# Sums and masks over two key blocks at once, eight exponential tiles, and key rotation in two products, in a decoder layer on eight cores

## The chip, the cores and the metric

The kernel runs on the 8 cores of one Trainium2 chip. Each core works on its own quarter of the queries of one of two sequences; the cores don't exchange data. The metric is the device time in microseconds of the slowest core. Engines are named as in the profile: PE (TensorE), ACT (ScalarE), DVE (VectorE), POOL (GpSimd), SP (SyncE, which issues DMAs).

## The reference

One layer of a hybrid decoder over x of shape (2, 8192, 1024). A combined input projection feeds two mixers. The first is latent attention with four heads: queries from a rank of 256, keys and values from a rank of 128, a rotary part of 64 dimensions shared by the heads, normalised queries and keys, causal softmax over 8,192 keys. The second is a short gated convolution. Their gated and normalised outputs go through one output projection into the residual; then a gate (sigmoid of a projection) scales a projected per-layer input.

```python
q = rms_norm(q, g_q); k = rms_norm(k, g_k)
k = concatenate([k[..., :128], apply_rope(k[..., 128:], cos, sin)])   # t1*cos - t2*sin, t2*cos + t1*sin
s = einsum('bqhd,bkhd->bhqk', qb, k) / sqrt(192)
s = where(k_pos <= q_pos, s, NEG_INF)
o = einsum('bhqk,bkhd->bqhd', softmax(s), v)
x = x + concatenate([y_attn, y_conv]) @ w_o
return x + sigmoid(rms_norm(x, g_pl) @ w_plg) * (p @ w_pl)
```

## The kernel before

**Stages.** A core first projects its own 2,048 queries in four windows of 512 (kinds `xs`, `za`, `cq`, `q`, `cv`, `cn` in the code). Then it makes the keys and values of all 8,192 positions in 16 groups of 512 (`kv`, 22 steps a group), with tables of angles for four groups at a time (`trk`). Attention runs beside the groups as soon as the first ones are there. Then comes the output stage per window: output projection (`wo`), normalisation (`rn`), gate and per-layer input (`pg`).

**Attention.** It goes by window m (0 to 3), head (0 to 3) and key block of 128 keys (16m + 16 blocks). A tile is one key block against 512 queries, scores transposed: keys on partitions. Its steps are `s` (PE, lines 942 and 944: two matmuls into one of three PSUM banks), `e` (ACT, line 1187: exponential into a bf16 tile `pt`), `k` (POOL, line 1578, shown in the profile at its helper's line 1510: multiplication by a mask of 128 columns, only for the last 16 blocks of a head) and `v`. `v` holds two instructions: on PE the product with the values (line 952), on DVE the running sum of the exponentials (line 1474, in the profile at its helper's line 1237; the first two blocks of a head are copies, line 1471). Even and odd blocks have a running sum each, so a head has two f32 tiles `racc` of 512 columns; two heads' worth exist. At the head's end PE sums them over partitions (line 958) and `oe` and `yn` scale, gate and normalise the head's output (`yo`, then `sza`). The last 16 blocks of a head come in fours that see 512, 384, 256 and 128 columns of the queries. `NPT` = 6 tiles `pt` are used in turn; the exponential of tile b waits for product and sum of tile b - 6.

**Order.** Every engine runs its instructions in the order of one list, which a planner writes out ahead (`plan`, `Course.run`). It keeps a clock for each engine and a cost for each step (`WORK`, and `work` for `s`, `e`, `v`), and always takes the step that can start first; a flow's `yields` is a handicap in us (0.3 for the attention flows and key groups, 1.0 for the angle tables, none for outputs). The start of a step with work on several engines is the earlier one:

```python
return (min(max(ready, self.clock[e]) for e in used) if used else ready), ready
```

So a step `v`, which has PE and DVE work, is placed by the clock of whichever of the two is less far on. `needed` names what a step has to follow; it has an entry for each wait that the programs below issue.

**Keys.** In a group, POOL multiplies the rotary part of the keys by its gain (step 5, `krg`), by the row's scale (step 7), by cosine and sine (steps 8 and 9: two instructions each of 128 elements, `ra` and `rb`), subtracts and adds (step 11, `krd`) and copies (step 12). POOL also issues the loads of x for the key groups (`xk`), and the loads of the output stage's weights and of `pT`. SP loads the residual `x1` of a window once the window before it is finished, and stores the outputs.

**Memory.** Regions are reused by stage: `KcT`, `KrT` and `Vp` lie where the first stage had its scratch; `n1` is the integer scratch of the angle tables 1 to 3; `pT` holds the per-layer input of the output stage.

## Time and profile before

| | us |
|---|---|
| median of 3 runs | 1033.7 |
| runs | 1033.5, 1033.7, 1091.4 |
| profiled execution: time | 1032.8 |
| profiled execution: span of the slowest core (core 7) | 1031.2 |
| spans of the eight cores | 1025.2 to 1031.2 |
| PE busy | 893.0 (87%) |
| DVE busy | 768.0 (74%) |
| ACT busy | 734.6 (71%) |
| POOL busy | 261.9 (25%) |

Busy time is the time in which at least one instruction of the engine is running, so that instructions that overlap count once; the mean of one instruction is given beside it and can be longer than the pitch at which they follow each other. The ends of matmuls are modelled: one that stands alone counts for longer than its columns take in a row of many. "Idle before" is idle time of the engine just ahead of an instruction, with the one that released it. The granted clock is a share of 2.4 GHz. The program's own time is 1.6 us longer than the span.

### The profile page before, as it was taken

The numbers are of one execution on the slowest core, as the hardware profiler recorded it, in microseconds if no ns is written. First come the engines' busy times: TensorE is split into PE (matmuls) and PEld (weight loads), VectorE is DVE, ScalarE is ACT, GpSimd is POOL, SyncE is SP. The second block draws the span as 40 slices with busy tenths as digits, with TensorE's granted clock in tenths as the row PEclk, the third lists the DMA queues.
The fourth block names the chain that finished last, engine by engine and source line by source line (L and its number), as shares of the span: only waits on it lengthen the run. The fifth ranks groups of instructions, "written<-read, shape, count | busy, mean of one in ns | idle before, by whom it ended". The sixth has DMA issues, their size and how long they took to land.

```text
span 1031.2 us, 21725 instructions; the slowest of 8 cores (1025.2 to 1031.2 us)
## 1 busy us (share of the span) xinstructions
PE 893.0 (87%) x5260; PEld 468.7 (45%) x5260; DVE 768.0 (74%) x1274; ACT 734.6 (71%) x1380; POOL 261.9 (25%) x443
## 2 busy tenths in 40 slices
PE   0788978898867898889879999999999999999977
PEld 0245635464546555444535554443444444444323
DVE  0779674656866887898969688998869769769635
ACT  2275773755765778888778788899778868768635
POOL 3000000000076683556524252430404003003100
PEclk9999998999989899999989899999999999999988
DMA  9972012006174432202250000290000140140142
GB/s 210 187 146 61 1 33 52 1 1 95 29 124 79 65 64 43 43 1 42 43 123 3 1 2 2 39 157 1 1 2 1 62 113 2 54 121 2 51 123 82
DMA packets 16391, 58.35 MB, mean 57 GB/s; under 512 B 2448, under 2 KB 2576, under 8 KB 13328
## 3 DMA queue, kind: packets, MB, share of 16 engines
q0 software_dynamic: 5328, 29.13, 18.0%
q1 hardware_dynamic: 10944, 27.83, 8.8%
q8 instruction: 50, 0.82, 0.3%
q14 instruction: 69, 0.57, 0.2%
HBM read 77.70 MB, written 8.39 MB: 83 GB/s over the span
## 4 chain that ended last, share of the span: by engine, by line
PE 56%; issue 11%; ACT 11%; DVE 11%; DMA 5%; POOL 3%; SPq 1%; ACTq 1%; DVEq 1%; POOLq 0%
PE bk L942 8%; PE bk L795 8%; PE bk L952 8%; PE bk L944 8%; ACT pt L1187 5%; PE bk L806 4%; PE bk L981 3%; DMA x<-x_resT 3%; PE bk L1000 3%; PE bk L900 3%; PE bk L958 3%; POOL pt L1510 3%; DVE racc L1237 2%; PE bk L901 2%; DMA idf<-ident 2%
## 5 line engine op out<-in xcount | busy, mean ns | idle before, releaser
L1187 ACT ACTIVATE pt<-bk,rstdk 128x512 bf16<-128x512 f32 (+3 forms) x640 | 369.1, 626 | 62.1 <-PE bk L944 36.3
L1237 DVE TENSOR_TENSOR racc<-racc,pt 128x512 f32<-128x512 f32 (+3 forms) x608 | 376.4, 673 | 41.4 <-ACT pt L1187 20.8
L942 PE MATMUL bk<-QpT,KcT 128*128 128x512 bf16 (+3 forms) x640 | 224.5, 354 | 14.8 <-ACT pt L1187 11.8
L1510 POOL TENSOR_TENSOR pt<-pt,maskb 128x128 bf16<-128x128 bf16 x256 | 154.7, 628 | 315.8 <-ACT pt L1187 315.1
L952 PE MATMUL bk<-pt,Vp 128*128 128x512 bf16 (+3 forms) x640 | 211.5, 350 | 16.2 <-POOL pt L1510 14.9
L944 PE MATMUL bk<-QrT,KrT 128*128 128x512 bf16 (+3 forms) x640 | 224.5, 354 | 0.0
L942 PEld LDWEIGHTS bk<-QpT,KcT 128*128 128x128 bf16 x640 | 62.9, 98 | 95.3 <-issue 51.9
L952 PEld LDWEIGHTS bk<-pt,Vp 128*128 128x128 bf16 x640 | 62.1, 98 | 96.1 <-issue 48.1
L900 PE MATMUL bk<-w_kv,xk 128*128 128x192 bf16 x512 | 79.3, 252 | 4.8 <-ACT cst L1138 2.7
L944 PEld LDWEIGHTS bk<-QrT,KrT 128*128 128x128 bf16 x640 | 63.3, 99 | 42.6 <-issue 0.7
L1513 POOL DMA_DIRECT2D xk<-x_kvT x16 | 9.9, 622 | 267.8 <-PE bk L795 221.7
L901 PE MATMUL bk<-xk 128*128 128x128 bf16 x512 | 77.9, 224 | 0.0
L1000 PE MATMUL bk<-x1b,s_w_plg 128*128 128x512 bf16 x256 | 63.0, 386 | 2.6 <-DVE x1b L1240 2.4
L900 PEld LDWEIGHTS bk<-w_kv,xk 128*128 128x128 bf16 x512 | 51.3, 100 | 9.5 <-issue 6.7
L901 PEld LDWEIGHTS bk<-xk 128*128 128x128 bf16 x512 | 51.3, 100 | 2.5 <-issue 0.3
L1221 ACT ACTIVATE x1b<-x 128x512 bf16<-128x512 f32 x32 | 19.8, 628 | 35.5 <-DVE x L1237 35.5
L806 PE MATMUL bk<-xh,wo_cc 128*128 128x260 bf16 x256 | 37.6, 288 | 6.7 <-DVE xh L1240 6.4
L1237 DVE TENSOR_TENSOR x<-bk,x 128x512 f32<-128x512 f32 x32 | 21.3, 687 | 28.4 <-DMA x<-x_resT 15.2
L1000 PEld LDWEIGHTS bk<-x1b,s_w_plg 128*128 128x128 bf16 x256 | 25.3, 99 | 35.4 <-issue 7.2
L1376 DVE SCALAR_TENSOR_TENSOR uu<-prod,cpp,uu 128x512 f32<-128x512 f32 x32 | 23.9, 747 | 22.3 <-ACT uu L1111 21.5
L1026 ACT ACTIVATE ez<-bk 128x512 f32<-128x512 f32 x32 | 19.1, 596 | 28.6 <-PE bk L795 25.6
L1237 DVE TENSOR_TENSOR eg<-bk,eg 128x512 f32<-128x512 f32 x32 | 22.1, 690 | 22.1 <-PE bk L1011 12.9
(171 smaller groups left out, 1420.8 us busy)
## 6 DMA issues: line engine op xcount, KB each, us to landing
xk<-x_kvT POOLq DMA_DIRECT2D x16, 1024.0 KB, 11.0
xo<-x_ownT SPq DMA_DIRECT2D x32, 260.0 KB, 4.0
x<-x_resT SPq DMA_DIRECT2D x4, 2048.0 KB, 11.5
outT<-outst SPq DMA_DIRECT2D x32, 256.0 KB, 2.0
s_w_o<-w_o POOLq DMA_DIRECT2D x1, 2048.0 KB, 16.6
s_w_plg<-w_plg POOLq DMA_DIRECT2D x1, 2048.0 KB, 29.2
posq_i<-pos_own SPq DMA_DIRECT2D x1, 1024.0 KB, 11.2
wo_za<-w_za POOLq DMA_DIRECT2D x2, 512.0 KB, 30.5
```

What stands on the lines that cost most here:

```text
L795: ins = pe.matmul(view, lhsT=w[:, c, col:col + 128], rhs=xhs[m % 2][:, c, :].rearrange("p (s t) -> p s t", s=4)[:, :, 2:130], start=c == 0 ...
L806: ins = pe.matmul(view, lhsT=w[:, c, col:col + 128], rhs=xhs[m % 2][:, c, 260 * tp:260 * tp + 260], start=c == 0, stop=c == 7)
L900: pe.matmul(kv, lhsT=xc, rhs=w_kv[:, c, :], start=c == 0, stop=c == 7)
L901: ins = pe.matmul(gram, lhsT=xc, rhs=xc, start=c == 0, stop=c == 7)
L942: pe.matmul(ps[:, c0:512], lhsT=KcT[:, kb * 128:(kb + 1) * 128], rhs=QpT[a][:, h, c0:512], start=True, stop=False)
L944: pe.matmul(ps[:, c0:512], lhsT=KrT[:, kb * 128:(kb + 1) * 128], rhs=QrT[a][:, h, c0:512], start=False, stop=True).then_inc(*sig("s", a, b))
L952: pe.matmul(bank("OT", a, h)[:, c0:512], lhsT=Vp[:, kb, :], rhs=pt[b % NPT][:, c0:512], start=kb == 0, stop=kb == key_blocks(a) - 1).then_ ...
L958: ins = pe.matmul(bank("rs", a, b)[:, :], lhsT=ones_f[:], rhs=racc[2 * (b % 2) + i][:], start=i == 0, stop=i == 1)
L1000: ins = pe.matmul(bank("pg", a, b)[:, :], lhsT=w_plg[:, c, 128 * b:128 * b + 128], rhs=x1b[:, c, :], start=c == 0, stop=c == 7)
L1187: act.activation(out=pt[b % NPT][:, c0:512], in_=bank("S", a, b)[:, c0:512], func=AF.Exp, scale=rstdk[:, kb, h:h + 1], bias=0.0).then_inc( ...
L1237: return dve.tensor_tensor(out=out_, in0=a, in1=b, op=op)
L1510: return pool.tensor_tensor(out=out_, in0=a, in1=b, op=op)
```

## The change

- The four f32 running sums become two tiles of two rows (`racc[h % 2]`, even and odd blocks), and the `pt` tiles one tensor with `NPT` = 8 rows. DVE adds (or, for the head's first two blocks, copies) two neighbouring blocks in one instruction. This is a step and a flow of its own, `r`, placed once every two tiles; `v` holds only PE's product.
- POOL masks two neighbouring blocks in one instruction; it waits for the exponential of the second. PE's products of both blocks wait for that mask. The exponential of tile b waits for the product of tile b - 8 and the pair's sum that holds it.
- Cosine and sine products of the keys are one instruction of 256 elements each. `rb` is now laid out with the halves in place, so the subtraction and addition read the other half of it.
- The planner's costs follow: `k` 0.75 for a pair (0.6 for one before), `r` 0.17 + 1.06n, steps 8 and 9 of a key group 0.8 on POOL (1.3 before).
- To make room, `n1` moves onto the last quarter of `Vp` and `pT` onto the first angle table. The second angle table therefore waits for the last own projections.

```diff
-NPT = 6
+NPT = 8
...
-               {ACT: 0.9, DVE: 0.69, POOL: 0.8}, {ACT: 0.2, DVE: 1.0}, {ACT: 0.2, POOL: 0.8}, {DVE: 0.35, POOL: 1.3},
-               {ACT: 0.2, POOL: 1.3}, {ACT: 0.2}, {DVE: 0.9, POOL: 1.4}, {PE: 0.25, POOL: 0.55}, {ACT: 0.55},
+               {ACT: 0.9, DVE: 0.69, POOL: 0.8}, {ACT: 0.2, DVE: 1.0}, {ACT: 0.2, POOL: 0.8}, {DVE: 0.35, POOL: 0.8},
+               {ACT: 0.2, POOL: 0.8}, {ACT: 0.2}, {DVE: 0.9, POOL: 1.4}, {PE: 0.25, POOL: 0.55}, {ACT: 0.55},
...
-        "s": [{}], "e": [{}], "k": [{POOL: 0.6}], "v": [{}]}
+        "s": [{}], "e": [{}], "k": [{POOL: 0.75}], "v": [{}], "r": [{}]}
...
-    return {"s": {PE: 0.44 * n}, "e": {ACT: 0.26 + 0.43 * n}, "v": {PE: 0.22 * n, DVE: 0.17 + 0.53 * n}}[kind]
+    return {"s": {PE: 0.44 * n}, "e": {ACT: 0.26 + 0.43 * n}, "v": {PE: 0.22 * n}, "r": {DVE: 0.17 + 1.06 * n}}[kind]
...
         if m == 1:
-            after((("kvs", 0, 0), 0))
+            after((("kvs", 0, 0), 0), *[last(x) for x in (("q", 3, 3), ("za", 3, 3), ("cv", 3, 3), ("cn", 3, 0))])
...
         if was >= 0:
-            after((("v", window_of(was), was), 0))
+            after((("v", window_of(was), was), 0), (("r", window_of(was), was - was % 2), 0))
     elif kind == "k":
-        after((("e", m, b), 0))
+        after((("e", m, b + 1), 0))
     elif kind == "v":
-        after((("k" if block_of(m, b) >= 16 * m else "e", m, b), 0))
+        after((("k", m, b - b % 2) if block_of(m, b) >= 16 * m else ("e", m, b), 0))
+    elif kind == "r":
+        after((("k", m, b) if block_of(m, b) >= 16 * m else ("e", m, b + 1), 0))
...
-                 Flow([("k", m, it) for m, it in tiles if block_of(m, it) >= 16 * m], 1),
+                 Flow([("k", m, it) for m, it in tiles if block_of(m, it) >= 16 * m and it % 2 == 0], 1),
+                 Flow([("r", m, it) for m, it in tiles if it % 2 == 0], 1, 0.3),
                  Flow([("v", m, it) for m, it in tiles], 1, 0.3)]
...
-    pt = [A("pt%d" % i, [128, 512], BF16) for i in range(NPT)]
-    racc = [A("racc%d" % i, [128, 512], F32) for i in range(4)]
+    pt = A("pt", [128, NPT, 512], BF16)
+    racc = [A("racc%d" % i, [128, 2, 512], F32) for i in range(2)]
...
+    end = pos[0]
+    pos[0] = kreg + 32768 + 12288
     n1 = A("n1", [128, 1024], I32)
+    pos[0] = end
...
+    end = pos[0]
+    pos[0] = trig_reg
     pT = A("pT", [128, 2, 512], BF16)
+    pos[0] = end
...
-                act.wait_ge(*on("racc", ma, was))
+                act.wait_ge(*on("racc", ma, was - was % 2))
...
-            elif kind == "v":
+            elif kind == "r":
                 h, kb = head_of(a, b), block_of(a, b)
                 c0 = c0_of(a, kb)
-                rc, ptb = racc[2 * (h % 2) + kb % 2], pt[b % NPT]
-                dve.wait_ge(*on("pm" if kb >= 16 * a else "pt", a, b))
-                if kb < 2:
-                    if kb == 0 and (a or h >= 2):
+                sums, two = racc[h % 2], pt[:, b % NPT:b % NPT + 2, c0:512]
+                if kb >= 16 * a:
+                    dve.wait_ge(*on("pm", a, b))
+                else:
+                    dve.wait_ge(*on("pt", a, b + 1))
+                if kb == 0:
+                    if a or h >= 2:
                         dve.wait_ge(*on("rs", *((a, h - 2) if h >= 2 else (a - 1, h + 2))))
-                    dve.tensor_copy(out=rc[:], in_=ptb[:]).then_inc(*sig("racc", a, b))
+                    dve.tensor_copy(out=sums[:], in_=two).then_inc(*sig("racc", a, b))
                 else:
                     dve.wait_ge(*on("racc", a, b - 2))
-                    tt(rc[:, c0:512], rc[:, c0:512], ptb[:, c0:512], ALU.add).then_inc(*sig("racc", a, b))
+                    tt(sums[:, :, c0:512], sums[:, :, c0:512], two, ALU.add).then_inc(*sig("racc", a, b))
...
-                    tt(ra[:, :, 0:32], krg[:, :, 0:32], cK, ALU.mult)
-                    tt(ra[:, :, 32:64], krg[:, :, 32:64], cK, ALU.mult)
+                    tt(halves(ra), halves(krg), bc(cK, 2, 2), ALU.mult)
                 elif st == 9:
-                    tt(rb[:, :, 0:32], krg[:, :, 32:64], sK, ALU.mult)
-                    tt(rb[:, :, 32:64], krg[:, :, 0:32], sK, ALU.mult).then_inc(*sig("krb", a))
+                    tt(halves(rb), halves(krg), bc(sK, 2, 2), ALU.mult).then_inc(*sig("krb", a))
...
-                pool.wait_ge(*on("pt", a, b))
-                edge = pt[b % NPT][:, c0:c0 + 128]
-                tt(edge, edge, maskb[:, (c0 // 128 % 2) * 4 + r % 4, :], ALU.mult).then_inc(*sig("pm", a, b))
+                pool.wait_ge(*on("pt", a, b + 1))
+                edge = pt[:, b % NPT:b % NPT + 2, c0:c0 + 128]
+                mask = (c0 // 128 % 2) * 4 + r % 4
+                tt(edge, edge, maskb[:, mask:mask + 2, :], ALU.mult).then_inc(*sig("pm", a, b))
```

## Rows read from the trace of the kernel before

**Rows 1.** The page, part 1: busy us, share of the span, instructions.

```profile
PE 893.0 (87%) x5260; PEld 468.7 (45%) x5260; DVE 768.0 (74%) x1274; ACT 734.6 (71%) x1380; POOL 261.9 (25%) x443
```

**Rows 2.** Windows by stage: stretch, length, busy us (instructions) per engine, clock, DMA.

```profile
0.00:280.00 280.00, 220.19 (x1257) 124.49 (x1258) 177.48 (x276) 161.82 (x301) 9.67 (x23) 0.95 0.37 75
280.00:740.00 460.00, 406.69 (x2807) 227.45 (x2804) 379.36 (x666) 369.01 (x735) 217.85 (x369) 0.95 0.28 47
740.00:957.00 217.00, 206.23 (x959) 92.19 (x959) 172.53 (x276) 164.57 (x278) 33.81 (x50) 1.00 0.14 42
957.00:1031.00 74.00, 59.93 (x242) 24.52 (x241) 38.61 (x60) 39.20 (x67) 0.59 (x1) 0.90 0.27 89
```

**Rows 3.** The page, part 4: the chain that ended last, by engine.

```profile
PE 56%; issue 11%; ACT 11%; DVE 11%; DMA 5%; POOL 3%; SPq 1%; ACTq 1%; DVEq 1%; POOLq 0%
```

**Rows 4.** The same chain in order of time: start us, us, what.

```profile
803.96 1.73 PE bk L1000 x8
...
984.37 11.63 DMA x<-x_resT
```

**Rows 5.** Windows of a plain and two masked stretches (PE, PEld, DVE, ACT, POOL).

```profile
770.00:786.00 16.00, 16.00 (x76) 7.25 (x74) 16.00 (x27) 16.00 (x26) 0.00 (x0) 1.00 0.00 1
...
649.00:659.50 10.50, 9.06 (x53) 4.17 (x50) 10.00 (x16) 8.80 (x19) 10.36 (x16) 1.00 0.00 2
681.70:692.10 10.40, 9.04 (x52) 4.09 (x51) 9.37 (x16) 8.71 (x18) 10.14 (x16) 1.00 0.95 158
```

**Rows 6.** Timeline of DVE in window 3: start, us, what, idle before.

```profile
762.05 1.41 DVE L1240 SCALAR_TENSOR_TENSOR x1b<-x,cpp,rb 128x512 bf16<-128x512 f32 x2 [0.40 <-ACT rb L1022]
763.38 25.01 DVE L1237 TENSOR_TENSOR racc<-racc,pt 128x512 f32<-128x512 f32 x40
...
796.34 0.91 DVE L1240 SCALAR_TENSOR_TENSOR x1b<-x,cpp,rb 128x512 bf16<-128x512 f32 x1
```

**Rows 7.** Timeline of POOL, 566 to 660 us.

```profile
566.44 0.61 POOL L1510 TENSOR_TENSOR krg<-krg,rsx 128x256 f32<-128x256 f32 x1 [0.61 <-ACT rsx L1022]
...
568.64 0.86 POOL L1510 TENSOR_TENSOR rb<-krg,trig 128x128 f32<-128x128 f32 x2
571.33 1.69 POOL L1510 TENSOR_TENSOR pt<-pt,maskb 128x128 bf16<-128x128 bf16 x4 [1.83 <-ACT pt L1187]
...
649.05 10.44 POOL L1510 TENSOR_TENSOR pt<-pt,maskb 128x128 bf16<-128x128 bf16 x16 [23.67 <-ACT pt L1187]
```

**Rows 8.** Tiles racc and trig: duration ns minimum, median, maximum.

```profile
L1237 DVE TENSOR_TENSOR racc<-racc,pt x608: 274/683/1623, 306.9 to 957.0; 128x512 f32<-128x512 f32 x104, 128x384 f32<-128x384 f32 x16, 128x256 f32<-128x256 f32 x16, 128x128 f32<-128x128 f32 x16
...
L1237 DVE TENSOR_TENSOR trig<-trig,n x4: 1215/1254/1360, 91.6 to 495.1; 128x1024 f32<-128x1024 f32 x4
```

**Rows 9.** DVE's groups by form, 649.0 to 660.6 us: busy us, mean ns, idle.

```profile
L1237 DVE TENSOR_TENSOR racc<-racc,pt 128x384 f32<-128x384 f32 x4 | 2.9, 778 | 0.0
L1237 DVE TENSOR_TENSOR racc<-racc,pt 128x256 f32<-128x256 f32 x4 | 2.3, 644 | 0.0
```

**Rows 10.** Timeline of DVE at three other places.

```profile
278.44 0.68 DVE L1237 TENSOR_TENSOR sza<-bk,ez 128x512 bf16<-128x512 f32 x1
279.04 0.68 DVE L1237 TENSOR_TENSOR trig<-posf,invf 128x512 f32<-128x512 f32 x1
...
613.65 1.21 DVE L1237 TENSOR_TENSOR racc<-racc,pt 128x512 f32<-128x512 f32 x1
...
972.01 0.75 DVE L1240 SCALAR_TENSOR_TENSOR sza<-yo,cpp,ry 128x512 bf16<-128x512 f32 x1
```

**Rows 11.** Waits over the whole span: us in total, times, longest us.

```profile
ACT pt L1187 <- PE bk L944: 36.3, 62, 4.1
...
PE bk L942 <- ACT pt L1187: 11.8, 24, 2.5
...
ACT pt L1187 <- PE bk L952: 10.8, 17, 1.6
...
ACT pt L1187 <- DVE racc L1237: 10.5, 22, 1.1
```

More of the change, by code:

```diff
@@ L151, in work @@
     kind, m, it = item
[L152 removed]
+    if kind not in ("s", "e", "v", "r"):
         return WORK[kind][st]
     n = (512 - c0_of(m, block_of(m, it))) / 512.0
[L155 removed]
+    return {"s": {PE: 0.44 * n}, "e": {ACT: 0.26 + 0.43 * n}, "v": {PE: 0.22 * n}, "r": {DVE: 0.17 + 1.06 * n}}[kind]
 TAKES = {("uk", 0): lambda a, b: [("uk", a, b)],
@@ L378, in needed @@
         if was >= 0:
-            after((("v", window_of(was), was), 0))
+            after((("v", window_of(was), was), 0), (("r", window_of(was), was - was % 2), 0))
     elif kind == "k":
-        after((("e", m, b), 0))
+        after((("e", m, b + 1), 0))
     elif kind == "v":
-        after((("k" if block_of(m, b) >= 16 * m else "e", m, b), 0))
+        after((("k", m, b - b % 2) if block_of(m, b) >= 16 * m else ("e", m, b), 0))
+    elif kind == "r":
+        after((("k", m, b) if block_of(m, b) >= 16 * m else ("e", m, b + 1), 0))
         h = head_of(m, b)
         if block_of(m, b) == 0:
-            after((("oe", m, h - 2), 0) if h >= 2 else (("oe", m - 1, h + 2), 0))
+            after((("oe", m, h - 2), RS) if h >= 2 else (("oe", m - 1, h + 2), RS))
     elif kind == "oe" and st == 0:
-        after((("v", m, tile_no(m, b, key_blocks(m) - 1)), 0))
+        after((("v", m, tile_no(m, b, key_blocks(m) - 1)), 0), (("r", m, tile_no(m, b, key_blocks(m) - 2)), 0))
     elif kind == "oe" and st == 3 and b == 0:
@@ L412, in __init__ @@
         self.todo, self.live, self.yields, self.banks, self.now = list(items), live, yields, banks, []
+RS = 0
 LAG = 0.2
@@ L618, in build_once @@
     w_kv = A("w_kv", [128, 8, 192], BF16)
+    trig_reg = pos[0]
     trig0 = A("trig0", [128, 2, 16, 32], F32)
@@ L950, in tensor_program @@
                     evacuated(pe, "OT", a, h)
-                pe.wait_ge(*on("pm" if kb >= 16 * a else "pt", a, b))
-                pe.matmul(bank("OT", a, h)[:, c0:512], lhsT=Vp[:, kb, :], rhs=pt[b % NPT][:, c0:512], start=kb == 0,
+                if kb >= 16 * a:
+                    pe.wait_ge(*on("pm", a, b - b % 2))
+                else:
+                    pe.wait_ge(*on("pt", a, b))
+                pe.matmul(bank("OT", a, h)[:, c0:512], lhsT=Vp[:, kb, :], rhs=pt[:, b % NPT, c0:512], start=kb == 0,
                           stop=kb == key_blocks(a) - 1).then_inc(*sig("pv", a, b))
@@ L955, in tensor_program @@
                 evacuated(pe, "rs", a, b)
-                pe.wait_ge(*on("racc", a, tile_no(a, b, key_blocks(a) - 1)))
+                pe.wait_ge(*on("racc", a, tile_no(a, b, key_blocks(a) - 2)))
                 for i in range(2):
-                    ins = pe.matmul(bank("rs", a, b)[:, :], lhsT=ones_f[:], rhs=racc[2 * (b % 2) + i][:],
+                    ins = pe.matmul(bank("rs", a, b)[:, :], lhsT=ones_f[:], rhs=racc[b % 2][:, i, :],
                                     start=i == 0, stop=i == 1)
@@ L1185, in scalar_program @@
                     act.wait_ge(*on("pv", ma, was))
-                    act.wait_ge(*on("racc", ma, was))
-                act.activation(out=pt[b % NPT][:, c0:512], in_=bank("S", a, b)[:, c0:512], func=AF.Exp,
+                    act.wait_ge(*on("racc", ma, was - was % 2))
+                act.activation(out=pt[:, b % NPT, c0:512], in_=bank("S", a, b)[:, c0:512], func=AF.Exp,
                                scale=rstdk[:, kb, h:h + 1], bias=0.0).then_inc(*sig("pt", a, b))
@@ L1510, in tt, with halves @@
             return pool.tensor_tensor(out=out_, in0=a, in1=b, op=op)
+        def halves(t):
+            return t[:].rearrange("p s (a b) -> p s a b", a=2)
         def load_xk(G):
@@ L1565, in gpsimd_program @@
                         pool.wait_ge(*on("trk", a - 1))
-                    tt(krd[:, :, 0:32], ra[:, :, 0:32], rb[:, :, 0:32], ALU.subtract)
-                    tt(krd[:, :, 32:64], ra[:, :, 32:64], rb[:, :, 32:64], ALU.add).then_inc(*sig("krh", a))
+                    tt(krd[:, :, 0:32], ra[:, :, 0:32], rb[:, :, 32:64], ALU.subtract)
+                    tt(krd[:, :, 32:64], ra[:, :, 32:64], rb[:, :, 0:32], ALU.add).then_inc(*sig("krh", a))
                 elif st == 12:
```

3 lines of the change are left out of this document (2 added, 1 removed).

## The prediction

> **What bounds the kernel now.** I read the page's busy shares first [rows 1]: PE 87% of a span of 1031.2 us, DVE 74%, ACT 71%, POOL 25%. That says PE, but it is a mean over stages, so I cut the span at the places where the work changes [rows 2]. Up to 280 us the core makes its own projections; no instruction of the change lies there. From 280 to 740 us key groups are made beside the attention of windows 0 to 2: PE is busy 406.7 of 460 us, DVE 379.4. From 740 to 957 us window 3 runs beside the output stage: PE 206.2 of 217, at full granted clock. The last 74 us are output stage alone, PE 59.9. The chain of waits agrees: PE is 56% of it, ACT and DVE 11% each [rows 3].
>
> Then I read what an attention tile costs where nothing else runs. In a plain stretch PE is never idle, busy 16.00 us of 16.00 [rows 5]; eight matmuls of 512 columns back to back hold the chain for 1.73 us [rows 4], 0.216 each, so a tile's three take 0.65 us. DVE added 40 tiles in 25.01 us [rows 6], 0.625 each, and just keeps up. **Plain stretches are PE's.** In the masked part of a head it is different. POOL multiplies 16 masks, and they take 10.44 us, 0.65 each [rows 7], though PE's share is small: 16 masked tiles have 5,120 columns against 8,192 of 16 whole ones, which take 16 x 0.65 = 10.4 us, so an estimate of 6.5 us of PE. PE's busy figure there (9.0 of 10.4 us [rows 5]) holds the modelled ends of matmuls that stand alone. ACT is busy 8.7 to 8.8. So in a masked stretch DVE and POOL set the pace, and I ask why. One mask takes 0.42 us (four in 1.69 us where DVE is quiet [rows 7]), a 512-element sum 0.683 us (median [rows 8]); yet in the masked stretch a sum of 384 elements takes 0.778 us and one of 256 0.644 [rows 9]. **They wait for each other**: what the mask adds to the sum is 2.9 / 4 - 0.49 = 0.23 us, where 0.49 is the pitch without POOL, 0.625 less 128 elements at 1.05 ns (a 1,024-element tensor_tensor takes 1.22 us at least [rows 8], 0.537 more than one of 512).
>
> There are 16 such stretches (four windows, four heads); in seven of them nearly nothing but attention runs on PE, the others have key groups in between.
>
> **The change, part by part.**
> 1. Sums of two blocks (320 instead of 640). Duration per pair from [rows 8]: 1.22 instead of 2 x 0.683, 0.15 us less. But neighbouring sums overlap: pitch 0.625 against 0.683, so a pair takes 1.16 instead of 1.25 us, 0.09 less. By the pitch of the rows 320 pairs give 29 us of DVE time. Of the 320 pairs 192 are plain. Their 17 us of DVE lie beside PE, which is busy all the time [rows 5]: worth 0 in pure stretches. Where key groups run, DVE is busy 82% and a little comes through. Bounds 0 and -6 us; I take -3, as DVE waits there mostly for others.
> 2. Masks of two blocks (128 instead of 256), masked sums. No row has a POOL multiplication of 2 x 128 bf16. From below: 0.60 us, the 256-element product of krg in fp32 [rows 7] (0.61 in the row shown); two masks are 0.84. What counts is what it adds to the sum beside it: at least 0.23 (as one mask now), at most 0.52 (a 256-element krg product made the sum beside it 1.21 us instead of 0.69 [rows 10]). I take 0.46, twice one mask, as it is nearest to the row of the same number of elements. The four sizes of pair without POOL: 1.16, 0.89, 0.62, 0.36, mean 0.76; with 0.46 that is 1.22 us a pair, 9.8 us for eight against 10.4. With 0.52 it is 10.2; with 0.23 it would be 7.9 and ACT's 8.8 would bound. So 0.7 us a stretch, at most 1.6, at least 0. The waits it adds: a mask now waits for the second exponential, 0.65 us later; behind it POOL has key products and xk loads, and POOL is busy 218 of 460 us there [rows 2], so 0. The pair's sum waits on DVE for the same, with only other sums and key steps behind it, which a pair done in one go repays. Seven stretches in full 4.9, nine at about a third 2.1 to 3: **-8 us** (0 to -26).
> 3. Order on DVE. Before, product and sum of a tile are one step, which the planner puts in line at the earlier of PE's and DVE's clock (`begin` takes the min). DVE-only steps of others then queue behind sums that PE's idle clock pulled in: of eight x1b products two run at 762 us, forty sums follow, and the next x1b comes at 796.34 us [rows 6], so the gate projection starts at 804.0 [rows 4]. With sums as steps of their own ("r"), x1b goes ahead of them, the projection could start some 30 us earlier, and the third one (24 us of span, now after attention at 962 us) fits inside attention. Its PE work, 80 matmuls or 17 us, only moves. What it wins is the idle it fills before 957 us (10.8 us), what it costs is the cover that it now gives to the end of the last head: from the head's last sum to its last sza product it is 957 to 973 us [rows 10], and less the sums over partitions and the 4 matmuls of yn PE would be idle for some 10 us. The x_resT load of 11.63 us [rows 4] before the last output block would be early, but its cover (64 matmuls of w_o, 14 us) is gone with it. Net 0 there, bounds -14 (PE's idle after 957) and +10. The key groups' DVE steps get the same help between 280 and 740 us, where PE idles 53 us: -3. Together -3.
> 4. Eight tiles instead of six. The exponential waits for product and sum of eight tiles before; a pair is only free as a whole, so one tile of slack is won. ACT's waits for sums and products are 10.5 and 10.8 us, PE's for ACT's tiles 11.8 [rows 11]. Bounds 0 and -10, I take -3.
> 5. Rotary products on POOL: two instructions of 256 for four of 128, per group 4 x 0.43 = 1.7 to 2 x 0.61 = 1.2 us [rows 7], 8 us over 16 groups, off the path except before krd. I take -1 (0 to -4). No DMA is added or removed. n1 moves over the end of Vp, so the second angle table waits for the last own products. Its first step now starts at 279.04 us, right behind the last sza product on the same DVE queue [rows 10]: 0. pT moves to the old angle table, which is free by then: 0.
>
> **Sum.** -3 -8 -3 -3 -1 = -18 us against the profiled execution's 1032.8 us: 1014.8. The median of the runs is 0.9 above that execution, so 1015.7; I say **1016**.
>
> **Rivals.**
> (a) The gain of DVE time reaches PE fully, as the order was what starved it. For: the 34 us hole before 796 us, 53 us of PE idle between 280 and 740. Against: PE's work is the same, and window 3 has only 10.8 us of PE idle. Half of masked (13), 12 of the 53, 6 from window 3: 1033.7 - 31 = 1003.
> (b) Nothing to speak of: masks and sums take turns on one port, so joining them saves fixed costs only, and the plain part is PE's. The row for it is the 0.23 us a mask adds to each sum [rows 9]. At 0.52 a pair, eight pairs take 10.2 us and 16 stretches give -3: 1031. 
> (c) Slower. A mask pair needs both exponentials and then waits behind a sum of up to 1.22 us; the planner gives it 0.75 us, and PE's queue holds the scores of later tiles behind the product that waits for it, so ACT starves for scores (it already waits 36.3 us for them [rows 11]). From a pair pitch of 1.30 us (two of today's) this loses; at 1.50, 128 pairs lose 26 us, and the 10 us of the other parts don't come either, as an ACT without scores delays the plain tiles behind: 1060. Against: today's masks already take 0.68 in a stretch where the planner has 0.6, and PE has 4 us to spare.
> (d) The planner's greedy order shifts elsewhere, either way, by some 20 us; no row can tell.
>
> **Chances.** Forecast 0.43 (1007 to 1025), (a) 0.20, (b) 0.24, (c) 0.07, (d) 0.06. Two per cent is about what a measurement of this kernel can tell from no change: under 1013.0 or over 1054.4 us. Faster takes all of (a), a third of the forecast's range and a third of (d): 0.37. Slower is (c) and a share of (d): 0.09. The range leaves out (c) and the ends of (a): 996 to 1037.
>
> **What would show it.** Step 1: 208 racc sums of 128x1024 with about 1.22 us, and plain stretches in which PE is still never idle. Step 2: eight masks per stretch in 9.8 us, POOL's mask 0.6 alone and over 1 us beside a sum; 7.9 would say that they don't share. Step 3: x1b products in one block, gate projections from about 770 us, and PE idle after the last head. Step 4: fewer than 10 us of ACT waiting for sums. I am wrong if plain stretches change their pace, or if PE's idle between 280 and 740 us grows.

## The result

The changed kernel takes **1025.2 us** (median of four runs, 1024.0 to 1025.6) against 1033.6 for the kernel before in the same session (1032.6 its fastest). The ratio is 0.992 with a 95% interval of 0.991 to 0.993, so 8.4 us or 0.8% are won: clear of chance, within 2%, and less than half of the 18 us forecast. Below, a time in us for a difference between two variants is the difference of their ratios to the kernel before, times 1033.6; each ratio is good to some 1.5 us, where nothing else is said. In some executions of three kernels (all six of all_two, three of six of js6, most of load3) one to four cores had a granted clock near 0.93, the others near 0.95, and their spans are some 8 to 17 us longer; there the cores without it are compared too.

The page of the profile after: busy us by engine (part 1) and the chain of waits by engine (part 4), beside [rows 1] and [rows 3].

```profile
PE 887.1 (87%) x5260; PEld 471.5 (46%) x5260; DVE 742.2 (73%) x954; ACT 730.4 (71%) x1380; POOL 228.1 (22%) x283
...
PE 61%; DVE 13%; issue 9%; ACT 9%; DMA 4%; POOL 2%; SPq 1%; DVEq 0%; ACTq 0%; POOLq 0%
```

DVE and POOL have 320 and 160 instructions fewer and are 25.8 and 33.8 us less busy; the span fell by 9.0 us, from 1031.2 to 1022.2. So most of the saved engine time is not span. The window from 280 to 740 us after (busy us and instructions of PE, PEld, DVE, ACT, POOL, then clock, DMA share, GB/s) stands against [rows 2]:

```profile
280.00:740.00 460.00, 407.55 (x2864) 233.24 (x2862) 368.37 (x452) 375.13 (x750) 192.41 (x233) 0.96 0.22 39
```

PE is idle for 52.4 us in it, as before (53.3), but does 57 matmuls more. A cut by the work is clearer: from the key groups' start (273 us; this stretch is called the mixed part below) to the end of window 2, from there to the end of window 3, and the tail. Windows of the kernel before, then of the one after:

```profile
273.00:693.20 420.20, 371.06 (x2704) 215.70 (x2703) 344.37 (x610) 331.02 (x672) 206.89 (x353) 0.95 0.30 50
693.20:957.10 263.90, 248.93 (x1156) 110.59 (x1155) 214.51 (x344) 206.53 (x348) 44.77 (x66) 1.00 0.12 37
957.10:1031.19 74.09, 59.86 (x241) 24.52 (x241) 38.51 (x59) 39.20 (x67) 0.59 (x1) 0.89 0.27 89
```

```profile
273.00:679.20 406.20, 359.39 (x2678) 214.48 (x2676) 325.23 (x414) 326.96 (x665) 179.78 (x219) 0.96 0.22 40
679.20:944.90 265.70, 250.74 (x1188) 113.30 (x1188) 207.78 (x218) 208.06 (x358) 38.10 (x41) 0.99 0.23 54
944.90:1022.16 77.26, 61.37 (x242) 24.56 (x241) 39.75 (x62) 38.85 (x67) 0.59 (x1) 0.86 0.26 85
```

The mixed part is 14.0 us shorter, window 3 is 1.8 us and the tail 3.2 us longer. A part of the 14.0 is only moved: the mixed part holds 26 matmuls fewer and window 3 holds 32 more, since the transposed keys of the last group (`KrT`) are written at 698 us, inside window 3, where they were at 643 us before. The tail's matmul count is the same; its granted clock is 0.86 for 0.89, by which 60 us of PE's work take some 2 us more (an estimate from the two clocks).

### The profile page after: what moved, and what is told of

Its sections match the earlier page's. It is cut to its first block, busy times and chain, and to the rows that moved or that the text cites. A ratio compares the mean times of both kernels' runs of the same rounds, so it can differ in the third digit from the quotient of the medians.

```text
span 1022.2 us, 20489 instructions; the slowest of 8 cores (1018.5 to 1022.2 us)
## 1 busy us (share of the span) xinstructions
PE 887.1 (87%) x5260; PEld 471.5 (46%) x5260; DVE 742.2 (73%) x954; ACT 730.4 (71%) x1380; POOL 228.1 (22%) x283
## 4 chain that ended last, share of the span: by engine, by line
PE 61%; DVE 13%; issue 9%; ACT 9%; DMA 4%; POOL 2%; SPq 1%; DVEq 0%; ACTq 0%; POOLq 0%
PE bk L953 8%; PE bk L806 8%; PE bk L955 8%; PE bk L966 8%; PE bk L817 5%; DVE racc L1251 5%; PE bk L911 4%; PE bk L995 4%; PE bk L1014 4%; ACT pt L1201 3%; PE bk L912 2%; POOL pt L1527 2%; DMA x<-x_resT 2%; PE bk L972 2%; DMA idf<-ident 2%
## 5 line engine op out<-in xcount | busy, mean ns | idle before, releaser
L1201 ACT ACTIVATE pt<-bk,rstdk 128x512 bf16<-128x512 f32 (+3 forms) x640 | 366.6, 627 | 53.8 <-PE bk L955 26.1
L1251 DVE TENSOR_TENSOR racc<-racc,pt 128x1024 f32<-128x1024 f32 (+3 forms) x304 | 344.4, 1133 | 68.4 <-POOL pt L1527 30.1
L953 PE MATMUL bk<-QpT,KcT 128*128 128x512 bf16 (+3 forms) x640 | 221.5, 351 | 13.7 <-ACT pt L1201 10.0
L955 PE MATMUL bk<-QrT,KrT 128*128 128x512 bf16 (+3 forms) x640 | 222.1, 351 | 0.0
L966 PE MATMUL bk<-pt,Vp 128*128 128x512 bf16 (+3 forms) x640 | 192.6, 350 | 18.3 <-POOL pt L1527 17.8
L1527 POOL TENSOR_TENSOR pt<-pt,maskb 128x256 bf16<-128x256 bf16 x128 | 127.3, 1006 | 309.8 <-ACT pt L1201 309.4
L912 PE MATMUL bk<-xk 128*128 128x128 bf16 x512 | 80.0, 226 | 0.0
L1040 ACT ACTIVATE ez<-bk 128x512 f32<-128x512 f32 x32 | 19.1, 596 | 28.8 <-PE bk L806 25.8
## 6 DMA issues: line engine op xcount, KB each, us to landing
xk<-x_kvT POOLq DMA_DIRECT2D x16, 1024.0 KB, 10.4
s_w_o<-w_o POOLq DMA_DIRECT2D x1, 2048.0 KB, 17.7
posq_i<-pos_own SPq DMA_DIRECT2D x1, 1024.0 KB, 9.6
```

Of the source, the lines that this page charges most:

```text
L912: ins = pe.matmul(gram, lhsT=xc, rhs=xc, start=c == 0, stop=c == 7)
L953: pe.matmul(ps[:, c0:512], lhsT=KcT[:, kb * 128:(kb + 1) * 128], rhs=QpT[a][:, h, c0:512], start=True, stop=False)
L955: pe.matmul(ps[:, c0:512], lhsT=KrT[:, kb * 128:(kb + 1) * 128], rhs=QrT[a][:, h, c0:512], start=False, stop=True).then_inc(*sig("s", a, b))
L966: pe.matmul(bank("OT", a, h)[:, c0:512], lhsT=Vp[:, kb, :], rhs=pt[:, b % NPT, c0:512], start=kb == 0, stop=kb == key_blocks(a) - 1).then_ ...
L1201: act.activation(out=pt[:, b % NPT, c0:512], in_=bank("S", a, b)[:, c0:512], func=AF.Exp, scale=rstdk[:, kb, h:h + 1], bias=0.0).then_inc( ...
L1251: return dve.tensor_tensor(out=out_, in0=a, in1=b, op=op)
```

## What the parts of the change look like in the trace after

**Plain sums.** DVE's groups by form over the span (busy us, mean ns, idle before and its releasers), the plain stretch like that of [rows 5], and the extremes of the tile racc (ns minimum, median, maximum):

```profile
L1251 DVE TENSOR_TENSOR racc<-racc,pt 128x1024 f32<-128x1024 f32 x208 | 260.7, 1253 | 44.4 <-ACT pt L1201 17.7 <-POOL pt L1527 11.5 <-DVE racc L1251 0.6
...
748.00:764.00 16.00, 16.00 (x75) 7.23 (x74) 14.75 (x13) 16.00 (x26) 0.00 (x0) 1.00 0.80 132
...
L1251 DVE TENSOR_TENSOR racc<-racc,pt x304: 407/1225/1742, 306.7 to 949.0; 128x1024 f32<-128x1024 f32 x104, 128x768 f32<-128x768 f32 x16, 128x512 f32<-128x512 f32 x16, 128x256 f32<-128x256 f32 x16
```

208 joined sums of 1.25 us in the mean (the median of all forms is 1.22), as forecast. The Trainium skill ("VectorE: DVE Perf Modes", TRN2 errata section) gives the duration of N elements as (N+151)/0.96 ns; worked out from it, 1,024 elements are an estimate of 1,224 ns, and the trace agrees. DVE is down from 16.00 to 14.75 us of 16 and PE stays at 16.00: a plain stretch is PE's, and nothing comes of it.

**Masked stretches.** POOL's timeline of one mask with DVE quiet and of a masked stretch, DVE's groups by form in that stretch, and its window:

```profile
560.83 0.67 POOL L1527 TENSOR_TENSOR pt<-pt,maskb 128x256 bf16<-128x256 bf16 x1 [1.13 <-ACT pt L1201]
...
670.90 1.34 POOL L1527 TENSOR_TENSOR pt<-pt,maskb 128x256 bf16<-128x256 bf16 x1 [0.27 <-ACT pt L1201]
672.47 6.20 POOL L1527 TENSOR_TENSOR pt<-pt,maskb 128x256 bf16<-128x256 bf16 x5 [0.23 <-ACT pt L1201]
...
L1251 DVE TENSOR_TENSOR racc<-racc,pt 128x1024 f32<-128x1024 f32 x3 | 4.3, 1421 | 0.9 <-POOL pt L1527 0.7
L1251 DVE TENSOR_TENSOR racc<-racc,pt 128x768 f32<-128x768 f32 x2 | 2.5, 1235 | 0.2
L1251 DVE TENSOR_TENSOR racc<-racc,pt 128x512 f32<-128x512 f32 x2 | 1.9, 971 | 0.2
...
668.60:678.70 10.10, 8.26 (x48) 3.88 (x46) 8.78 (x8) 7.68 (x18) 9.54 (x9) 1.00 0.01 2
```

Four of the 16 stretches have nothing but attention in them now; their eight masks take 10.0 us (this one), 10.0, 10.3 and 11.6, the last with the issues of four weight loads among them (2.2 us). Before there were seven, from 10.4 to 11.7. The best are near the 9.8 of the forecast. But the limit is another than I worked out. I let the mask add 0.46 us to a sum; it adds 1.421 - 1.225 = 0.20 at 1,024 elements and, against the 0.683 us of a 512-element operation [rows 8], 0.29 at 512. The mask itself grows from 0.67 us alone to 1.24 by its pitch (five in 6.20 us), beside sums of every size from 1,024 elements down. **The pace of the masks on POOL sets the stretch**, not DVE's: POOL is busy 9.54 of 10.10 us, DVE 8.78. The Trainium skill ("SBUF — State Buffer", Who interferes with whom) has the port pair as a lock held for the whole instruction. By that, a pair would cost the sum and the mask alone one after the other, an estimate of 0.82 + 0.67 = 1.49 us (0.82: the mean of 1.22, 0.96, 0.69 and 0.42, of which 0.96 and 0.42 are worked out with 1.04 ns an element); 1.24 was measured, so here they overlap in part.

**Order on DVE.** DVE around the first output block, and the issue of the output weights and the first gate projection:

```profile
828.24 7.04 DVE L1254 SCALAR_TENSOR_TENSOR x1b<-x,cpp,rb 128x512 bf16<-128x512 f32 x8
835.20 4.08 DVE L1251 TENSOR_TENSOR racc<-racc,pt 128x768 f32<-128x768 f32 x5
...
727.96 0.60 POOL L1601 DMA_DIRECT2D s_w_o<-w_o  x1
...
833.35 1.02 PE L1014 MATMUL bk<-x1b,s_w_plg 128*128 128x512 bf16 x4
...
944.94 0.38 PE L1014 MATMUL bk<-x1b,s_w_plg 128*128 128x512 bf16 x1
```

The eight x1b products now stand in one block, where forty sums stood between them [rows 6]. Yet the first gate projection is at 833 us, not at 770: the weights are issued at 728 us for 663, as the scales of the last key group (`rstdk`), for which they wait, are ready at 726 us for 662. So the third projection runs from 945 us, after the attention, where it was before. It covers the end of the last head (PE is not idle there), but takes the tail's full length.

**Waits** over the whole span (us, times, longest), beside [rows 11]:

```profile
DVE racc L1251 <- POOL pt L1527: 30.1, 33, 3.0
ACT pt L1201 <- PE bk L955: 26.1, 48, 3.3
...
ACT pt L1201 <- DVE racc L1251: 17.6, 23, 5.4
PE bk L953 <- ACT pt L1201: 10.0, 18, 1.8
```

ACT waits less for scores (26.1 for 36.3), but with eight tiles it waits longer for sums (17.6 for 10.5, one of them 5.4 us). That is the opposite of what eight tiles were to do, but it is not their doing: in b_split (below), with six tiles and only the order changed, the wait is already 19.1 us, and eight tiles in an order held take it from 17.0 us (split6) to 14.5 (h_tiles8).

## The experiments

All are of eight cores. Ratios are to the kernel before.

### The planner's step alone

**Sums as their own steps, nothing else** (b_split: the kernel before, six tiles, single operations):

```
-        "k": [{POOL: 0.6}], "v": [{}]}
+        "k": [{POOL: 0.6}], "v": [{}], "r": [{}]}
-    "v": {PE: 0.22 * n, DVE: 0.17 + 0.53 * n}
+    "v": {PE: 0.22 * n}, "r": {DVE: 0.17 + 0.53 * n}
+    elif kind == "r":
+        after((("k" if block_of(m, b) >= 16 * m else "e", m, b), 0))
+                 Flow([("r", m, it) for m, it in tiles], 1, 0.3),
```

> The kernel before, with one edit to its planner: the running sum of each tile is a step and a flow of its own (r, 0.17 + 0.53n on DVE), and v is PE's product alone. Instructions, six tiles, and masks are as before; only the order changes. Theory A: no change, 1032 to 1036 us, though the x1b products now come in one block. Theory B: most of the 8 us, 1026 us.

Measured: **1021.5 us, ratio 0.989 (0.987 to 0.991)**: 11.5 us faster than before, 3.3 faster than the whole change, and below the range of either theory. Its page, DVE at the first output block, the start of its third gate projection, its windows by the work, and two of its waits:

```profile
PE 889.8 (87%) x5260; PEld 467.8 (46%) x5260; DVE 770.3 (76%) x1274; ACT 730.9 (72%) x1380; POOL 265.9 (26%) x443
...
777.82 6.41 DVE L1243 SCALAR_TENSOR_TENSOR x1b<-x,cpp,rb 128x512 bf16<-128x512 f32 x8 [0.26 <-ACT rb L1025]
...
891.96 4.48 PE L1003 MATMUL bk<-x1b,s_w_plg 128*128 128x512 bf16 x20
...
273.00:681.00 408.00, 363.66 (x2707) 211.88 (x2707) 348.67 (x612) 330.36 (x675) 212.70 (x351) 0.97 0.20 40
681.00:958.60 277.60, 267.03 (x1241) 119.35 (x1239) 227.13 (x364) 219.73 (x374) 43.49 (x70) 0.99 0.25 67
958.60:1019.47 60.87, 43.80 (x162) 17.55 (x161) 25.83 (x39) 25.41 (x43) 0.00 (x0) 0.84 0.09 35
...
DVE racc L1240 <- POOL pt L1513: 20.2, 30, 2.1
ACT pt L1190 <- DVE racc L1240: 19.1, 25, 4.1
```

DVE does as much as before (770.3 us), in another order. x1b is one block at 778 us, and the third gate projection (80 matmuls) lies at 892 us, inside attention: window 3 is 13.7 us longer with 85 matmuls more and the tail 13.2 us shorter with 79 fewer, which nearly cancel, as the prediction said of them. PE's idle in window 3 is down from 15.0 to 10.6 us. The rest of the gain is the 12.2 us less in the mixed part, which the prediction gave 3 us. Of these only 4.8 us are less idle time of PE (49.1 to 44.3). PE's busy time fell by 7.4 us with three matmuls more, at a granted clock of 0.97 for 0.95; from 520 to 600 us it is 0.91 to 0.93 on the cores of the kernel before and 1.00 on all of b_split's. Over the whole span the clock is no higher (0.954 for 0.958), as b_split has the lower one in the tail (0.84 for 0.89) and before 273 us (0.92 for 0.95). What of this the new order brought about is not shown.

### The joined operations undone, the changed kernel's order held

Each of the joined operations is issued as two, on every engine at the same place and with the same waits:

```
-tt(sums[:, :, c0:512], sums[:, :, c0:512], two, ALU.add).then_inc(...)
+for i in range(2):
+    ins = tt(sums[:, i, c0:512], sums[:, i, c0:512], two[:, i, :], ALU.add)
+ins.then_inc(...)
```

for the sums (sums_two), the masks in the same way (masks_two), and both with the rotary products (all_two).

> The changed kernel, its order and all its waits kept, but each step r issues its sum as two instructions of one block each. Theory A (what was gained is the fixed cost that joined instructions save in the masked stretches): the pair's sums cost 1.25 us again instead of 1.16, 0.09 us in each of 128 masked pairs and a few plain ones beside key groups, so about 1031 us for 1025. Theory B (the gain is the new order of the steps, the joining is worth nothing): 1025 to 1026 us.

> The changed kernel, its order and waits kept, but each step k issues two masks of one block each. Theory A: POOL needs 0.84 us instead of 0.67 for a pair and must get in between sums twice; 8 pairs a stretch, 16 stretches, at 0.1 to 0.2 us: 1028 to 1035 us. Theory B: 1025 to 1026 us.

> The changed kernel, its order and waits kept, with sums, masks and the cosine and sine products of the keys issued as two instructions each, as before the change. What is left of the gain is that of order and of eight tiles. Theory A: 1033 us, as before. Theory B: 1026 us.

Measured: sums_two 1046.5 (ratio 1.013, 1.011 to 1.015), masks_two 1041.7 (1.009, 1.007 to 1.011), all_two 1054.9 (1.023, 1.019 to 1.027). That is 21, 17 and 32 us slower than the changed kernel, each beyond the range of both theories. Every run of all_two has cores at a clock of 0.93; its slowest core without it takes 1044.7 us (median of the runs), against 1023.5 in the change and 1044.5 in sums_two. So by the other cores all_two is 21 us slower than the change: the effects of sums and masks don't add up. sums_two adds 36 us to DVE's busy time, masks_two 35 us to POOL's, and more than half of the one and half of the other came through in the time. Waits of masks_two:

```profile
DVE racc L1251 <- POOL pt L1527: 62.8, 88, 3.1
ACT pt L1201 <- PE bk L955: 41.9, 71, 3.3
PE bk L966 <- POOL pt L1527: 33.4, 50, 1.4
```

Against the changed kernel DVE's wait for masks has doubled (30.1 us there) and PE's too (17.8). An order made for one duration is costly with another. This says nothing yet of what joining is worth where each kernel has its own order.

### Each part alone, the order made anew

Seven kernels fill the table between b_split and the change. All have the sums as own steps, the rotary products joined and n1 and pT moved; they differ in tiles (NPT) and in what is joined. The diff of each against the changed kernel is one of

```
-NPT = 8                                                            (all names with 6)
+NPT = 6
-Flow([("r", m, it) for m, it in tiles if it % 2 == 0], 1, 0.3)     (sums single)
+Flow([("r", m, it) for m, it in tiles], 1, 0.3)
-if block_of(m, it) >= 16 * m and it % 2 == 0], 1)                  (masks single)
+if block_of(m, it) >= 16 * m], 1)
```

with the waits, tiles and planned costs (sum 0.17 + 0.53 n, mask 0.6) that go with it.

> The changed kernel with masks joined and sums not: r is a step for each tile (0.17 + 0.53n), everything else as changed (eight tiles, rotary products joined), planned anew. Theory A (joined sums pay): 3 to 5 us slower than the changed kernel, 1029. Theory E (a sum that waits for its second tile, and keeps DVE and POOL's turn for 1.2 us, costs as much as it saves): 1021 to 1025 us.

> Nothing joined but the rotary products: sums and masks for each tile, sums as steps of their own, eight tiles in turn. Against b_split (1021.5 us) it has eight tiles for six and the joined rotary products. If the two more tiles pay: 1017 to 1019 us. If they let exponentials run further ahead of the key groups and delay them (the planner has the weight loads at 745 instead of 701): 1022 to 1026 us.

> The changed kernel with six exponential tiles, and with masks and running sums issued one tile at a time, each sum a step of its own; only the rotary products of keys stay joined, and the small moves of the copies and transposes stay. The planner orders it anew. Beside the kernel before with its sums as own steps (1021.5) it differs by the rotary products and the moves alone; beside the same kernel with eight tiles (1035.1) by the tile count alone. Theory A, the count of eight tiles costs the 13.5 us between those two: 1020 to 1024. Theory B, the rotary joining and the moved steps cost it, eight tiles nothing: 1033 to 1037. Both in part: 1025 to 1032.

> The changed kernel with six exponential tiles for eight, ordered anew; all else as changed. Theory A, eight tiles cost some 13 us by the order that they bring: 1012 to 1016. Theory F, joined sums and masks need the eight tiles, since a pair holds two tiles until both are done: slower, 1030 to 1045, and the time that ScalarE waits for sums to free a tile grows from 17.6 us to over 30. Neither: 1022 to 1028.

> Six tiles, masks of two neighbouring tiles in one operation, sums one tile each as steps of their own, rotary products joined. Theory A with the -10 us that joined masks brought at eight tiles: 1010 to 1014, the fastest of all. Theory F, a joined mask holds two of six tiles and gives that back: 1021 to 1030.

> Six tiles, running sums of two neighbouring tiles in one operation, masks one tile each, rotary products joined. Theory A, joined sums being worth nothing by themselves: 1020 to 1024, as with single sums. Theory F, a joined sum holds two of six tiles for longer: 1030 to 1045, with more than 30 us of ScalarE waiting for sums.

> The changed kernel with eight tiles and joined sums, its masks issued one tile at a time and the order made anew. It fills the last place of four: nothing joined 1035.1, masks joined 1024.8, both joined 1025.2. Theory M, a joined mask is what gives: 1033 to 1037. Theory S, either of the two alone gives it: 1023 to 1027. Theory G, every order made anew falls where it falls within some 15 us, and no part has a worth that adds up: any time between, most likely 1025 to 1040.

Measured, median us (ratio, interval):

| joined beside the rotary products | six tiles | eight tiles |
|---|---|---|
| nothing | split6 1029.0 (0.995, 0.994 to 0.997) | split8 1035.1 (1.002, 1.001 to 1.003) |
| masks | jm6 1043.1 (1.010, 1.008 to 1.011) | j_masks 1024.8 (0.993, 0.991 to 0.994) |
| sums | js6 1044.9 (1.010, 1.005 to 1.015) | j_sums 1032.3 (0.999, 0.998 to 1.000) |
| both | ring6 1031.8 (0.998, 0.997 to 0.999) | the change 1025.2 (0.992, 0.991 to 0.993) |

js6 falls into two groups: its three runs without slow-clocked cores take 1036.8 to 1039.9 us, the others 1049.8 to 1051.2. By the slowest core without it (median of the runs) js6 has 1036.3 us against 1027.3 in split6, so that joined sums cost 9 us there and not 15.

No column or row adds up. Joined masks are worth -9 us with eight tiles and +15 with six; joined sums -2 or 0 with eight tiles, +9 with six alone, and -12 there if masks are joined too. Eight tiles cost 6 us with nothing joined and save 17 with masks joined. split8 is beyond both of the times expected for it. Of the theories in which a part has a worth of its own, A falls from split6 on and S falls in j_sums; M is only 0.7 us off there and fits the column of eight tiles, but not that of six. F's sign is there in all three kernels with six tiles and something joined: ACT waits 42.2 us for sums in ring6, 48.0 in js6 (a core with the usual clock) and 30.2 in jm6, against 17.0 in split6. Yet the time does not follow that wait: ring6 has one of the longest and is the fastest of the three, and jm6 the shortest and is beyond F's range (1021 to 1030).

### One part changed, the order held in the other direction

So far the planner saw each part. In the next ones every engine has the same steps at the same places as a kernel already measured.

- h_rope: b_split, in which two rotary products become one;
- h_tiles8: split6 with eight tiles, for which the planner still counts six;
- h_sums: b_split, in which the second tile's step adds both tiles and the first tile's step is empty;
- h_sums8: the same edit on h_tiles8; h_masks8: jm6 with eight tiles, planned with six.

```
-        was = b - NPT          (planner, in h_tiles8 and h_masks8: NPT = 8)
+        was = b - 6
-    tt(rc[:, c0:512], rc[:, c0:512], ptb[:, c0:512], ALU.add)           (h_sums)
+    if b % 2:
+        tt(sums[:, :, c0:512], sums[:, :, c0:512], two, ALU.add)
```

> The kernel before with its sums as own steps (1021.5) and its order held; the rotary products of keys are one operation for two (16 key groups, two operations on POOL fewer in each). Theory G, operations count for little and order for much: 1020 to 1022. Rival, the joined rotary operations cost the 7.5 us that lie between 1021.5 and the same with rotary joined, steps moved and the order made anew (1029.0): 1027 to 1030.

> The kernel of six tiles in which only the rotary products are joined (1029.0), instruction for instruction in the same order on every engine, but with eight exponential tiles instead of six: the planner still counts on six, so that only the waits of ScalarE for a free tile change. Theory G, the count itself gives a little and what eight tiles cost (1035.1 with the planner told of them) is the order that the planner then makes: 1025 to 1029. Theory A, tiles in flight themselves cost time (ScalarE runs ahead, and VectorE and GpSimd meet more often): 1032 to 1036.

> The kernel before with its sums as own steps (1021.5), its order and its six tiles held; where the second tile of a pair had its sum, one operation now adds both (208 for 416), and nothing stands at the first tile's place. Theory G, fewer fixed costs on VectorE are worth little, and a first tile comes free one sum later: 1019 to 1024. Theory F, with six tiles that delay stops ScalarE: 1030 to 1045. If the joined sum itself gives what the prediction hoped (VectorE shorter by some 30 us): 1012 to 1017.

> The kernel of eight tiles with nothing joined but the rotary products, in the order that was planned for six (1026.6), its order held; the sums of two tiles are one operation at the second tile's place. Theory F, the 29 us that joining the sums cost with six tiles are a shortage of tiles: 1024 to 1030, and ScalarE's waits for a sum fall from 42.7 us to under 15. Rival, the loss is the first tile's late sum or the pair's wait for two masks, whatever the tiles: 1042 to 1055, with VectorE still waiting over 45 us for masks.

> The kernel with six tiles and joined masks (1043.1), order held, with eight tiles. Theory F, that kernel is slow because its tiles come free late: 1024 to 1032. Rival, the order that the planner made for it is the bad one: 1038 to 1043.

Measured: h_rope 1024.3 (0.992, 0.990 to 0.993), h_tiles8 1026.6 (0.993, 0.992 to 0.995), h_sums **1050.6** (1.016, 1.015 to 1.018), h_sums8 1038.2 (1.004, 1.003 to 1.006), h_masks8 1039.9 (1.006, 1.004 to 1.007). Page and waits of h_sums, then waits of h_sums8:

```profile
PE 895.8 (85%) x5260; PEld 468.1 (45%) x5260; DVE 728.7 (69%) x954; ACT 729.6 (69%) x1380; POOL 287.0 (27%) x443
...
DVE racc L1240 <- POOL pt L1514: 55.2, 94, 2.6
ACT pt L1190 <- DVE racc L1240: 42.7, 52, 4.9
```

```profile
DVE racc L1251 <- POOL pt L1525: 44.9, 81, 2.0
...
ACT pt L1201 <- DVE racc L1251: 12.1, 6, 4.2
```

**The tile count itself is worth -2 us** (h_tiles8 against split6, whose intervals overlap a little), or -4 with joined masks (h_masks8 against jm6), close to the -3 of the prediction. What eight tiles cost in split8 (+6) is thus the order that the planner makes when it knows of them, 9 us worse than its order for six. In jm6 too the order is to blame, not a shortage of tiles: with eight, ACT's wait for sums falls from 30.2 to 21.4 us and the time by only 4.

**Joined sums take 42 us off DVE's busy time** (728.7 against 770.3 in b_split) **and cost 28 us.** With six tiles ACT then waits 42.7 us for sums, for 19.1 in b_split: the pair's first tile comes free one sum later, and the sum needs both. DVE waits 55.2 us for masks, for 20.2. With eight tiles ACT's wait is 12.1 us (14.5 in h_tiles8), as theory F has it, and the cost falls from 28 to 12 us. But DVE still waits 44.9 us for masks (17.7 in h_tiles8), near the rival's 45, and the 1038.2 us lie between the two ranges: both are at work. How the 28 us split is not shown, as h_sums and h_sums8 also differ in the order that they hold. And both prices hold for an order made for single sums; with the order made anew joined sums cost 9 us with six tiles and won 2 with eight.

**Rotary.** h_rope is 2.8 us slower than b_split, above the 1020 to 1022 of theory G, but the intervals overlap: whether it costs anything is open. It did not give the -1 us expected. Of the 6.7 us between b_split and split6 the rest is the moved n1 and pT and the order made anew, which were not parted.

### Why the output stage comes late

load3 lets the planner count on the output weights sooner; kv02 lowers the handicap of the key groups.

```
-self.land(("wo", 0, 0), end, 14 * LOAD)                       (load3)
+self.land(("wo", 0, 0), end, 4 * LOAD)
-Flow([("kv", G, 0) for G in range(NG)], 3, 0.3, 2)            (kv02)
+Flow([("kv", G, 0) for G in range(NG)], 3, 0.2, 2)
```

> The changed kernel with one number of its planner changed: the output weights are planned to land 4 instead of 14 load times (23 instead of 81 us) after their issue; the trace has 18 to 34 us. The output stage then starts some 55 us earlier, at about 750 instead of 808 us, and its third block fits before attention's end. Theory C (the joined steps won 13 us up to window 3, and a late output stage gives 4 to 5 of them back): 1019 to 1021 us. Theory D (the pairs cost what they win inside attention, the place of the output stage is worth nothing): 1025 us.

> The changed kernel with the handicap of the key groups in the planner at 0.2 instead of 0.3, so that their steps go ahead of attention's on a tie. The groups' ACT-only steps no longer queue behind exponentials; the last group is planned to end at 520 instead of 736, the output stage at 695 instead of 821. Theory C: below 1021 us, but window 0 to 2 then run later. Theory D: 1025 us or more.

Measured: load3 1040.0 (1.003, 1.000 to 1.007); its three runs without slow-clocked cores take 1027.9 to 1029.7. In its profiled run two of the eight cores had a granted clock of 0.931 and spans of 1037 to 1038 us, the others 1020.5 to 1026.0, beside 1018.5 to 1022.2 for the change: no gain on these either. On a core with the usual clock (core 1) the first w_o product did move, from 808 to 752 us, and the third gate projection into attention (888 to 906 us), but the attention ended at 965 us for 945. kv02 1031.4 (0.998, 0.998 to 0.999): w_o from 689 us, the third projection at 829, the attention to 967. Theory C fell in both; D's range holds kv02, and load3 is 3 us above it. In these two the output stage inside the attention displaced the attention by as much as the tail got shorter, or more; its place was not worth anything in itself.

## Why the prediction missed

The range (996 to 1037) holds 1025.2, but the forecast of 1016 gave 18 us where 8.4 came. **The step that failed is the planner's order**: the sum prices it in step 3 alone, at -3 us, and puts it at nothing in steps 4 and 5. Against the sum, by steps:

1. **Sums, -3 us.** Durations and PE's 16.00 of 16.00 held. With the order made anew, joined sums gave -2 us (split8 to j_sums) and 0 (j_masks to the change). Right within what the runs can tell.
2. **Masked stretches, -8 us.** The pitch was nearly right (10.0 to 10.3 us for 9.8), for a wrong reason: the mask adds 0.2 to 0.3 us to a sum, not 0.46, and the 1.24 us of a mask on POOL are the bound. The nearest measurement is split8 to j_masks, -9 us, but jm6, +15 us with six tiles, shows that this is not the price of 16 stretches.
3. **Order on DVE, -3 us.** By itself the edit gives -11.5 us (b_split). x1b in one block, and the swap of window 3 with the tail at net 0, came as reasoned. What "the same help between 280 and 740 us" would bring was put at 3 us with no row for its size, where 12 us of span went. The bound -14 was kept for the wrong place, the tail. And in the change itself the third projection did not fit inside attention.
4. **Eight tiles, -3 us.** -2 to -4 with the order held, as forecast, but +6 with the planner's own order for them: 9 us of that are order, which this step left out.
5. **Rotary, -1 us.** +2.8 by h_rope, not clear of zero, and +6.7 with the moved tiles and the new order, which this step left out too. That the moves of n1 and pT cost 0 is thus not shown, and is open.

Step 3 alone does not explain the miss: with its measured -11.5 the sum would be some -26 us, three times what came. The 10 us that are missing went in steps 4 and 5, 17 us short together along the path below, and step 3 gave 8.5 us of that back (steps 1 and 2 are off by 1 us together); it is luck that the range holds the result. What failed is thus the **sum itself**: it adds parts as if each met the same order. The orders that the planner made are worth -11.5 us (the sums' own step), +9 (told of eight tiles and not six, nothing joined: split8 against h_tiles8) and -14 (the same with masks joined: j_masks against h_masks8), with the instructions the same in each of these pairs. By the ratios the way from before to the change is -11.5 (own step), +6.7 (rotary, moves, order), +6.4 (eight tiles), -9.3 (masks), -0.5 (sums) = -8.2. That is one path through the table; another gives each part another share.

Rival (a), that the order was what starved PE, gave 1003; b_split shows a third of its gain, the change a quarter. Rival (b), nothing comes of it, 1031, was 6 us off and right that masks and sums hinder each other. Rival (c) did not come in the change; a pair that holds up its first tile is a part of what cost h_sums its time. Rival (d), orders that shift by 20 us either way, which "no row can tell", had 6% and should have had the largest share: the nine kernels whose order was made anew, the change among them, spread from 1021.5 to 1043.1 us (load3 and js6, with their slow-clocked cores, left out). Since that is the spread of orders, it is not shown either that b_split owes its gain to the cause named in step 3: all kernels of the table have the sums as steps of their own too, and none is as fast.

Of the signs announced: 208 sums of 1.22 us, eight masks in about 9.8 us (10.0), a mask over 1 us beside a sum, x1b in one block came, and PE's idle between 280 and 740 us did not grow. PE idle after the last head did not (the third projection lies there), nor gate projections from 770 us (833), nor fewer than 10 us of ACT waiting for sums (17.6).

**Left open:** what it is in an order that makes it 10 us better, since PE's idle differs by many short waits and no single one, and in b_split its busy time too, by the granted clock; and whether the rotary products or the moved tiles cost anything.

## What to carry to other kernels

If a planner orders the work, a change of its model and a change of the instructions are two changes: measure each alone, the second with the order held. Here one edit of the model, the sum as a step of its own, gives 1021.5 us with the old instructions and beats the kernel with all of it. It is no recipe: orders of nearly the same work differ by 20 us here, and what a part seems worth depends on the order that it meets. Joining two neighbours' operations saves fixed cost, but holds both buffers until the later one is done; where the engine is not the bound, ask what waits for the first of the pair (28 us lost with 42 us of DVE time saved, in an order made for single sums).

## What the runs showed of the hardware

- A POOL mask of 256 bf16 elements takes 0.67 us alone and 1.24 us (pitch of five) beside joined DVE sums of 0.97 to 1.42 us, while the sum grows by only 0.2 to 0.3 us: of the two, POOL pays more of the contention.
- A joined mask costs POOL 1.24 us where two single ones took 2 x 0.65 in the same sort of stretch; alone 0.67 against 0.84. Beside sums, most of the saving is lost.
